# A hybrid decoder layer: the post-mix norm and residual move from the mixer into the FFN's tile preparation

**Profile.** The page is one execution under the profiler, slowest core; times in us unless marked ns, Lnnn a source line. Parts: engine busy times, 40 slices in busy tenths (PEclk is TensorE's granted clock), DMA queues, the critical chain, the costliest instruction groups (busy, mean ns, idle before and its releaser), DMA issues.

```text
span 1045.5 us, 18643 instructions; the slowest of 8 cores (1025.6 to 1045.5 us)
## 1 busy us (share of the span) xinstructions
PE 868.5 (83%) x6752; PEld 488.5 (47%) x6752; DVE 542.2 (52%) x865; ACT 477.9 (46%) x828; POOL 106.9 (10%) x158
## 2 busy tenths in 40 slices
PE   0156477898987979885789899999999999999986
PEld 0145365665655555552434344444444444444474
DVE  6976878988877878887223312331133212321131
ACT  4546357767575756645433721542135321411131
POOL 7502211111111101100004000000000000000000
PEclk9998599999988989896889999999999999999999
DMA  8864363653726363467724923300231003100220
GB/s 263 173 163 97 122 126 73 133 139 60 171 56 144 80 132 69 101 170 247 237 106 99 213 37 121 121 1 1 75 107 61 1 1 121 61 1 1 81 81 22
DMA packets 43196, 106.40 MB, mean 102 GB/s; under 512 B 5057, under 2 KB 18514, under 8 KB 41954
## 3 DMA queue, kind: packets, MB, share of 16 engines
q1 hardware_dynamic: 28994, 85.28, 25.2%
q0 software_dynamic: 14112, 19.93, 14.2%
HBM read 102.42 MB, written 34.23 MB: 131 GB/s over the span
## 4 chain that ended last, share of the span: by engine, by line
PE 62%; DVE 17%; ACT 9%; issue 7%; DMA 4%; DVEq 0%; ACTq 0%; SPq 0%
PE bankA L901 13%; PE bankV L901 13%; PE pairW L954 8%; PE pairO L954 7%; PE bankA L646 5%; DMA x1r<-x_scratch 3%; PE pairO L888 2%; PE bankA L659 2%; PE bankV L646 2%; DVE tp L1556 2%; DVE X L1569 1%; DVE X L1560 1%; PE pairW L868 1%; PE pairW L888 1%; PE pairW L858 1%
## 5 line engine op out<-in xcount | busy, mean ns | idle before, releaser
L1650 DVE TENSOR_TENSOR actT<-sgt,bankV 128x512 bf16<-128x512 f32 (+1 forms) x110 | 66.2, 607 | 219.8 <-PE bankV L901 177.7
L1231 ACT ACTIVATE sgt<-bankA 128x512 f32<-128x512 f32 (+1 forms) x110 | 57.6, 533 | 168.3 <-PE bankA L901 155.3
L901 PE MATMUL bankA<-h2T,wgA 128*128 128x512 bf16 (+1 forms) x440 | 92.2, 354 | 6.9 <-ACT sgt L1231 6.9
L901 PE MATMUL bankA<-h2T,wgB 128*128 128x512 bf16 (+1 forms) x440 | 90.6, 349 | 3.6 <-ACT sgt L1231 3.6
L901 PE MATMUL bankV<-h2T,wuA 128*128 128x512 bf16 (+1 forms) x440 | 91.8, 353 | 0.8 <-DVE actT L1650 0.8
L901 PE MATMUL bankV<-h2T,wuB 128*128 128x512 bf16 (+1 forms) x440 | 90.8, 350 | 0.0
L646 PE MATMUL bankA<-hT,win 128*128 128x256 bf16 (+3 forms) x648 | 81.3, 286 | 9.1 <-ACT vb L1043 6.8
L646 PEld LDWEIGHTS bankA<-hT,win 128*128 128x128 bf16 (+1 forms) x648 | 64.0, 105 | 21.3 <-issue 11.2
L901 PEld LDWEIGHTS bankA<-h2T,wgA 128*128 128x128 bf16 x440 | 40.4, 100 | 49.0 <-issue 9.7
L901 PEld LDWEIGHTS bankV<-h2T,wuA 128*128 128x128 bf16 x440 | 40.8, 100 | 43.6 <-issue 2.9
L901 PEld LDWEIGHTS bankV<-h2T,wuB 128*128 128x128 bf16 x440 | 40.1, 99 | 42.5 <-issue 1.8
(11 more groups left out here) (295 smaller groups left out, 1544.6 us busy)
## 6 DMA issues: line engine op xcount, KB each, us to landing
x_scratch<-xf SPq DMA_DIRECT2D x17, 512.0 KB, 3.7
x1r<-x_scratch SPq DMA_DIRECT2D x17, 512.0 KB, 5.5
x1o<-x_scratch SPq DMA_DIRECT2D x17, 512.0 KB, 4.4
wst<-w_in SPq DMA_DIRECT2D x8, 1032.0 KB, 8.9
xt<-xp SPq DMA_DIRECT2D x16, 512.0 KB, 6.2
xf<-xp SPq DMA_DIRECT2D x16, 512.0 KB, 11.3
yp<-ot SPq DMA_DIRECT2D x16, 512.0 KB, 2.9
wg_bf<-w_gate POOLq DMA_DIRECT2D x32, 176.0 KB, 4.4
```

What stands on the lines that cost most here:

```text
L901: ins = mm(bk[:, 0:ng], lhsT=wt[half][:, kt, c0:c0 + 128], rhs=h2T[:, kt, 0:ng], start=kt == 0, stop=kt == 7)
L1231: actv(sgt[ff % 2][:, 0:ng], bank("a", "gate", gi, ff)[:, 0:ng], AF.Silu).then_inc(*T.up("act_ffn", ("free", "gate", gi, ff), ("sgt", gi, ...
L1650: tt(actT[:, ff, 0:ng], sgt[ff % 2][:, 0:ng], bank("v", "up", gi, ff)[:, 0:ng], ALU.mult).then_inc(*T.up("dve_ffn", ("free", "up", gi, ff) ...
```

**Old kernel.**

| what | value |
|---|---|
| time, median of 3 runs | 1041.4 us (1038.73 to 1146.95) |
| the profiled execution's own time | 1047.02 us |
| its span on the slowest core | 1045.5 us (cores 1025.6 to 1045.5) |
| TensorE matmul busy | 868.5 us, 83% |
| VectorE busy | 542.2 us, 52% |
| ScalarE busy | 477.9 us, 46% |
| GpSimd busy | 106.9 us, 10% |
| chain that ended last | TensorE 62%, VectorE 17%, ScalarE 9%, issue 7%, DMA 4% |

**Task.**

```python
h = rms_norm(x, g_pre_mix)
proj = h @ w_in                                   # q, k, v, g, gk_lr, u
...                                               # GLA head group -> o_gla; S5 head group -> y5
mix = jnp.concatenate([o_gla, y5], axis=-1) @ w_o
x = x + rms_norm(mix, g_post_mix)                 # the post-mix norm and residual

h = rms_norm(x, g_pre_ffn)
f = (jax.nn.silu(h @ w_gate) * (h @ w_up)) @ w_down
x = x + rms_norm(f, g_post_ffn)
```

**Modification.** The mixer's back stage now only copies the raw output projection out of PSUM (`fe`, by ScalarE) and stores it in the scratch. The FFN's tile preparation loads it, takes squares and root (`squares`, `root`), scales it and adds the input, which is loaded into `x1o` (`fx1`), stores the sum back in the scratch (`xstore`), takes squares and root again and norms (`squares1`, `root`, `fhn_`). The roots are taken for two tiles at once. The order numbers of the output projection change from (32, 36) to (30, 34) on TensorE and those of its evacuation from (36, 42) to (33, 37) on ScalarE; the back stage stands ahead of the front stage where numbers are equal. The gate/up weight loads go to GpSimd's queue. The down stage leaves its result in `x1o` and waits for each output store.

```diff
+    def prep(gi):
+        return (((1, 2), 3, (4, 5), (6, 7), 8, (9, 10), (13, 14) if gi == 0 else (10, 11)),
+                ((13, 14), 15, (15, 16), (17, 18), 18, (18, 19), (20, 21)) if gi == 0 else
+                ((11, 12), 13, (14, 15), (16, 17), 18, (18, 19), (19, 20)))
...
     # GpSimd
+        def TAIL(i):
+            if i == LAST:
+                yield 1
+                g.wait_ge(*T.at("full", "g", LAST, 1))
+                wload_ffn("wg", 0, wgs[0], wg_b)
+                wload_ffn("wu", 0, wus[0], wu_b)
+                return
+            yield 0
+            g.wait_ge(*T.at("Hpb", LAST))
+            g.wait_ge(*T.at("mixg", LAST))
+            wload_ffn("wg", 1, wgs[1], wg_b)
+            yield 16
+            g.wait_ge(*T.at("full", "E", LAST))
+            wload_ffn("wu", 1, wus[1], wu_b)
...
     # SyncE
+        def fload(n):
             if n >= 2:
                 s.wait_ge(*T.at("fhn", n - 2))
-            s.dma_start(out=x1r[n % 2], in_=x1d[row0 + j * 128:row0 + (j + 1) * 128, :]).then_inc(
+                s.wait_ge(*T.at("x1_st", n - 2))
+            s.dma_start(out=x1r[n % 2], in_=x1d[n * 128:(n + 1) * 128, :]).then_inc(
                 *T.up("dma_x1r%d" % (n % 2), ("x1r", n), by=16))
+        def xload(n):
+            if n % 4:
+                s.wait_ge(*T.at("x1f", n - 1))
+            s.dma_start(out=x1o, in_=xrows(n)).then_inc(*T.up("dma_x1o", ("xl", n), by=16))
+        def xstore(n):
+            s.wait_ge(*T.at("x1f", n))
+            s.dma_start(out=x1d[n * 128:(n + 1) * 128, :], in_=x1r[n % 2]).then_inc(
+                *T.up("dma_x1st%d" % (n % 2), ("x1_st", n), by=16))
+        def pair(tiles):
+            for n in tiles:
+                fload(n)
+            for n in tiles:
+                xload(n)
+                xstore(n)
...
             if i == LAST:
-                yield 1
-                s.wait_ge(*T.at("full", "g", LAST, 1))
-                wload_ffn("wg", 0, wgs[0], wg_b)
-                wload_ffn("wu", 0, wus[0], wu_b)
-                yield 24
-                s.wait_ge(*T.at("carry", LAST))
+                yield 14
                 s.wait_ge(*T.at("full", "C", LAST, 3))
-                s.wait_ge(*T.at("attT", LAST))
                 s.dma_start(out=gpre_row, in_=g_pre_ffn.partition_broadcast(128)).then_inc(
                     *T.up("dma_gpre", ("gpre_row",), by=16))
+                fload(0)
                 xload(0)
+                yield 23.9
...
         for gi, (row0, ng, ydst, yrow0) in enumerate(groups):
-            if gi + 1 < len(groups):
-                for n in range(max(6, gfirst[gi + 1]), min(gfirst[gi + 1] + 4, 17)):
-                    xload(n)
+            nxt = nextgroup(gi)
+            if gi >= 1 and nxt:
+                pair(nxt[0:2])
+            if nxt[2:]:
+                pair(nxt[2:])
             for j in range(ng // 128):
                 o = gfirst[gi] + j
...
-                s.dma_start(out=ydst[yrow0 + j * 128:yrow0 + (j + 1) * 128, :], in_=ot).then_inc(
+                s.dma_start(out=ydst[yrow0 + j * 128:yrow0 + (j + 1) * 128, :], in_=x1o).then_inc(
                     *T.up("dma_y", ("y_out", o), by=16))
+                s.wait_ge(*T.at("y_out", o))
...
     # TensorE
             for ti in range(len(b.otiles)):
-                yield (32, 36)[ti]
+                yield (30, 34)[ti]
                 W = take(Fring(b, ti), "F", b.f0 + ti)
...
             for n in (2, 3):
-                yield (0.5, 0.6)[n - 2]
+                yield 9.7
                 tr(n)
...
     # ScalarE
-                yield (36, 42)[ti]
+                yield (33, 37)[ti]
...
-                seq("act_back", actv(junk, bank(Fring(b, ti), "F", f), AF.Square, accum_out=s_[:, 0:1]))
-                seq("act_back", actv(s_[:, 1:2], s_[:, 0:1], AF.Ln, bias=eps_t, scale=1.0 / D))
-                actv(s_[:, 2:3], s_[:, 1:2], AF.Exp, scale=-0.5).then_inc(
-                    *T.up("act_back", ("rsf", f), ("mixer_act",)))
+                a.copy(fe[f % 2], bank(Fring(b, ti), "F", f)).then_inc(
+                    *T.up("act_back", ("free", "F", f), ("fe", f), ("mixer_act",)))
+        def root(s_, tiles, ev):
+            c = slice(tiles[0] % 2, tiles[0] % 2 + len(tiles))
+            T.after(a, "act_ffn")
+            seq("act_ffn", actv(s_[:, 1, c], s_[:, 0, c], AF.Ln, bias=eps_t, scale=1.0 / D))
+            actv(s_[:, 2, c], s_[:, 1, c], AF.Exp, scale=-0.5).then_inc(*T.up("act_ffn", *[(ev, n) for n in tiles]))
...
+            actv(fhn[n % 2], x1r[n % 2], AF.Square, accum_out=fstF[:, 0, n % 2:n % 2 + 1]).then_inc(*T.up("act_ffn"))
...
     # VectorE
-            for ti in range(len(b.otiles)):
-                yield (38.5, 44.5)[ti]
...
-                seq("dve_back", stt(tmpo, bank(Fring(b, ti), "F", f), st2[:, f % 2, 2:3], gpm_row, ALU.mult, ALU.mult),
-                    ("free", "F", f))
-                v.wait_ge(*T.at("xf", f))
-                tt(xf[f % 2], xf[f % 2], tmpo, ALU.add).then_inc(*T.up("dve_back", ("x1", f), ("mixer_dve",)))
+        def fx1(n):
+            v.wait_ge(*T.at("rsF", n))
+            if n == 0:
+                v.wait_ge(*T.at("gpm_row"))
+            X1 = x1r[n % 2]
+            seq("dve_ffn", stt(X1, X1, fstF[:, 2, n % 2:n % 2 + 1], gpm_row, ALU.mult, ALU.mult))
+            v.wait_ge(*T.at("xl", n))
+            tt(X1, X1, x1o, ALU.add).then_inc(*T.up("dve_ffn", ("x1f", n)))
```

More of the change, by code:

```diff
@@ L170, in build_once @@
     gcol, glan, s5n, dsk = vec_t[:, 0:8], vec_t[:, 8:9], vec_t[:, 9:13], vec_t[:, 13:17]
-    st = P("st", [2, 4], F32); st2 = P("st2", [2, 4], F32)
-    fst = [P("fst%d" % i, [4], F32) for i in range(2)]; fst2 = [P("fst2_%d" % i, [4], F32) for i in range(2)]
+    st = P("st", [2, 4], F32)
+    fstF = P("fstF", [4, 2], F32); fstX = P("fstX", [4, 2], F32); fst2 = [P("fst2_%d" % i, [4], F32) for i in range(2)]
     ebls = [P("ebl%d" % i, [2, 17], F32) for i in range(2)]
@@ L239, in build_once @@
                   ("RTs", [16, XCOL], F32)],
-                 [("gpm_row", [D], F32), ("mixs", [4, BT], BF16), ("gv", [4, BT], F32), ("tz", [4, BT], F32),
-                  ("y5gb", [4, BT], BF16), ("sqb", [4, BT], BF16), ("tB", [BT], F32), ("tmpo", [D], F32),
-                  ("xf0", [D], F32), ("xf1", [D], F32), ("pad4", [240], F32),
+                 [("gpm_row", [D], F32), ("x1o", [D], F32), ("mixs", [4, BT], BF16), ("gv", [4, BT], F32), ("tz", [4, BT], F32),
+                  ("y5gb", [4, BT], BF16), ("sqb", [4, BT], BF16), ("tB", [BT], F32),
+                  ("fe0", [D], F32), ("fe1", [D], F32), ("pad4", [240], F32),
                   ("mixg0", [4, BT], BF16), ("mixg1_h0", [2, 16, NSEQ], F32), ("Sg", [4, 2, 128], F32),
@@ L245, in build_once @@
     wds = [r3["wdA"], r4["wdB"]]
-    x1o, ot, sgt, gpf_row = r4["x1o"], r4["ot"], [r4["sgt0"], r4["sgt1"]], r4["gpf_row"]
+    x1o, sgt, gpf_row = r4["x1o"], [r4["sgt0"], r4["sgt1"]], r4["gpf_row"]
+    junk = sgt[0].bitcast(BF16)
     h2Ts = [r5["h2T0"], r4["h2T1"]]
@@ L252, in build_once @@
     mixg = [r4["mixg0"], resh(h0t.rearrange("p a b c -> p (a b c)").bitcast(BF16), [4, BT])]
-    gpm_row, mixs, gv, tz, y5gb, sqb, tB, tmpo = [r4[k] for k in ("gpm_row", "mixs", "gv", "tz", "y5gb", "sqb", "tB", "tmpo")]
-    xf = [r4["xf0"], r4["xf1"]]
-    junk = sqb.rearrange("p a b -> p (a b)")
+    gpm_row, mixs, gv, tz, y5gb, sqb, tB = [r4[k] for k in ("gpm_row", "mixs", "gv", "tz", "y5gb", "sqb", "tB")]
+    fe = [r4["fe0"], r4["fe1"]]
     blocks = [Blk(0, [(xs, 128), (meta, NMETA)], SEQ, 0, 0)]
@@ L268, in nextgroup, with steps, xrows @@
         return list(range(gfirst[gi + 1], min(gfirst[gi + 1] + 4, 17))) if gi + 1 < len(groups) else []
-    def spots(gi):
-        return (14, 16, 18, 20) if gi == 0 else (6, 10, 14, 18)
+    def prep(gi):
+        return (((1, 2), 3, (4, 5), (6, 7), 8, (9, 10), (13, 14) if gi == 0 else (10, 11)),
+                ((13, 14), 15, (15, 16), (17, 18), 18, (18, 19), (20, 21)) if gi == 0 else
+                ((11, 12), 13, (14, 15), (16, 17), 18, (18, 19), (19, 20)))
+    def steps(gi, ff, *kinds):
+        nxt, out = nextgroup(gi), []
+        for kind in kinds:
+            for pair, when in enumerate(prep(gi)):
+                mine = nxt[2 * pair:2 * pair + 2]
+                if kind in (1, 4):
+                    if mine and when[kind] == ff:
+                        out.append((kind, mine))
+                else:
+                    out += [(kind, n) for n, at in zip(mine, when[kind]) if at == ff]
+        return out
+    def xrows(n):
+        return xs if n == 16 else xp[n * 128:(n + 1) * 128, :]
     def Xv(b):
@@ L423, in MIDG, with wload_ffn @@
                 *T.up("pool_mix", ("rsg", b.idx)))
+        def wload_ffn(nm, half, dst, src):
+            g.wait_ge(*T.at("cast", nm, half))
+            for kt in range(8):
+                g.dma_start(out=dst[:, kt, :], in_=src[kt * 128:(kt + 1) * 128, half * FH:(half + 1) * FH]).then_inc(
+                    *T.up("dma_%s%d" % (nm, half), (nm, half), by=16))
```

(203 more changed lines are left out.)

26 lines of the change are left out of this document (11 added, 15 removed).

**Estimate beforehand.** It took TensorE, nearly without pause in mixer blocks from q and k to gate projections and full in the FFN, as the bound. 1041.4 + 8 - 3 + 3 - 2 = 1047 us; it predicted 1046 us, range 1022 to 1062.

**Effect.** Change in run time: +4.1%.

The changed kernel takes 1.0412 times as long as the one before, with a 95% interval of 1.0339 to 1.0484: about 43 us more. The profiled execution took 1083.98 us.

A forecast was written before the change was run, and what follows sets the result against it.

The forecast's parts named there:

- I count -3 us: End of the mixer: shorter wait for residual loads, set against more serial steps per tile ahead of the transposes; net -3 us.
- -2 us for the wait: FFN group 0: a term of -2 us for the wait there, with TensorE taken as full in the FFN.
- +1 us a block, +8 us: Mixer: net of the moved output projection's wait and the relief, +1 us a block, +8 us in all.
- Both terms: Mixer block: TensorE waits about 1.9 us for `mixs`; against it, mask 0.5 us sooner and 0.5 to 1 us back.
- the wait for `mixg`: Mixer: the projection's second half no longer waits for `mixg`; with ScalarE freeing banks sooner, 0.5 to 1 us back.
- The forecast wait of 1.9 us: Mixer block: projection between q and k needs `mixs`, ending at 297.2, while q ends near 295.3; TensorE waits about 1.9 us.
- 0.5 us: Mixer block: with the post-norm passes off VectorE, the mask behind them starts perhaps 0.5 us sooner.
- a small help: End of the mixer: residual loads no longer queue behind gate/up weights, so the 5.18 us wait for `fhn` shrinks; no separate size.
- +1 us for each of three: FFN groups: next tiles' loads start some 2 us later, after the last output store, mostly hidden; +1 us for each group.

**Why the prediction was wrong: the chain of two norms at the mixer's end was not worked out.**

**The outcome.** I forecast 1046 us, little changed, with a range up to 1062 us. The changed kernel took 1.0412 times the time before (1.0339 to 1.0484), about 1084 us. Two causes were shown. The larger is the longer preparation of the first FFN tiles: without the post-mix norm of tiles 0 to 7 the kernel took 1.0110 of before, and the 28.0 us lost at the mixer's end and in group 0 (18.3 + 9.7) all came back. The other is the output projection's new place: with its old order numbers alone the kernel took 1.0232, and the mixer went from 324.5 us to 305.8 us, against 314.3 us before the change. With the old order and without that norm it took 0.9820.

**The step that failed: "I count -3 us" for the end of the mixer.** I saw that each tile got a square, a root, two passes and a load more, in series, and set a shorter wait for the loads against it, without laying the steps end to end. It was +18.3 us. In the trace of the changed kernel the chain for tiles 2 and 3 reads: `fhn`, the normed tiles 0 and 1, done at 505.95 us, loads issued at 504.70 and 506.42 us, the square of tile 3 at 514.05 us, tile 2 scaled and added by 518.67 us, the input of tile 3 issued at 519.16 us and used at 527.83 us, the second norm at 531.55 us, the transposes at 532.98 us, after TensorE had waited 15.99 us. Two tile buffers that are now held through two norms, and one residual buffer that all tiles share, put the loads in a line. With the residual's load and add left out for eight tiles the end of the mixer took 63.6 us against 73.3 us on the same four cores: 9.7 of their 17.3 us. That the shared buffer, rather than the loads themselves, makes these 9.7 us is read from the rows; a second buffer was not run. The rest is the first norm, its steps and its place in ScalarE's list: there the square of tile 0 waited 5.05 us for its load, ahead of the last block's `osq` (squares that the mixer needs), for which TensorE then waited 9.9 us (3.2 us without that norm). Before the change `osq` ran ahead of the first square (474.45 and 487.94 us).

**Group 0, "-2 us for the wait": +9.7 us.** I had treated group 0 as a stage in which TensorE is full and preparation is hidden. Two waits showed there. VectorE waited 8.03 us for the input of tile 7 in front of the running group's products, and TensorE 6.72 us behind VectorE; only 1.3 us of it stayed hidden. Without the residual for these tiles group 0 fell from 108.2 us to 96.5 us on the four cores. And the mixer's last projection, which runs among group 0's column tiles, was moved as well: TensorE waited 7.3 us there on every core for `mixs`, which VectorE makes as the projection's input. With the old order alone that wait was gone and group 0 took 103.9 us instead of 108.6 us.

**The mixer, "+1 us a block, +8 us": +10.2 us, near by luck.** Both terms were too small. The new order cost 18.7 us over seven blocks, 2.7 us a block. As means of the eight cores, against the changed kernel with the old order: the wait for `mixs` 1.5 us more a block (1.74 against 0.28 us), the wait for the evacuated values `vb` 0.7 us more (0.92 against 0.22 us), TensorE's busy time 1.1 us more for the same matmuls (39.2 against 38.1 us, at a granted clock of 0.91 against 0.94), the wait for `mixg` 0.3 us less, other waits 0.3 us less; the sum is 2.7 us. I had forecast the first and the wait for `mixg`, not the clock and not `vb`. The forecast wait of 1.9 us also took q as half of the 5.73 us of q and k, but q ran at the lower clock and took 3.62 us of them, so the wait in the block shown was 1.30 us. Against the cost stands the relief: with the old order the mixer was 8.5 us shorter than before the change, 1.2 us a block of the 5 us that left VectorE, where I had allowed 0.5 us. Which part of the relief (VectorE's passes, ScalarE's squares, the input loads) makes it was not separated.

**The weights' queue.** That the weight loads left SyncE's queue was taken as a small help. It is a large one given the new preparation: with them back there the kernel took 1.0544, and TensorE waited 12.8 us for the second up weights. It doesn't free the transfers themselves: the first tile's load still took 14.9 us (467.54 to 482.46 us) while the weights were in flight from the other queue and the DMA engines were 0.98 busy. The Trainium skill, page "DMA: Bandwidth & Descriptors", section "Issuing engines are not separate DMA queues", says that transfers of different engines run on the same 16 DMA engines and interleave; this trace fits that. How much of the loss at the mixer's end is the weights' share of these engines was not tested.

**The later groups, "+1 us for each of three": +1.6 us in all.** The loads started about 3 us after the last store, and most of that stayed hidden, since the whole stage grew by no more than this.

**What to carry to other kernels.**

When work moves from a stage that hides it to the preparation of the next one, write the chain of the first tiles at the seam end to end, buffer by buffer: how long each buffer is now held, and which load waits for it. A sum of the added instructions misses it; here a count of -3 us for the end of the mixer met +18.3 us. And test an order number by itself: one that seemed part of the change cost 18.7 us in the mixer and hid a real gain of 8.5 us. An order number also holds at the seam, where other work fills the places around it: the same one made TensorE wait 7.3 us in group 0.

**What the runs showed of the hardware.**

In the mixer block shown, a wait of 1.3 us cost TensorE more than its length: the eight matmuls behind it took 3.19 us instead of 1.72 us. It came after matmuls at a granted clock of 0.50, and the eight ran at 0.53 (almost all of it 1.2 GHz, of the two levels 1.2 and 2.4 GHz), four of them in 1.86 us against 1.03 us in the kernel before, where TensorE had gone from q to k without a pause and the clock had reached 1.00 by the projection. The Trainium skill, page "TensorE: Matmul & The Clock Gate", section "Part 1: The HAM clock gate", gives activity as what releases the throttle; these rows fit that. Over the mixer (140 to 440 us) the granted clock, as the mean of the eight cores, was 0.93 before, 0.91 after, 0.94 with the old order, and 0.95 with the old order on TensorE alone.
